# Layer 0's conditioning joined block by block, and group 0 transposed inside it

## What was changed

For layer 0's first eight blocks VectorE only copies the 256 columns out of PSUM; the bias, laid out as 128 x 16 columns by the host, is added once to the joined columns. Each pair of joins is issued right behind the next block, into PSUM bank 5. Group 0's four pairs of transposes, and the transposes of the spatial weights, are issued inside the loop over the blocks; ScalarE scales and shifts pairs 2 and 3 of group 0, VectorE pairs 0 and 1. The first projection waits for each pair by itself. VectorE normalises group 0 after block 3. GpSimd issues the first block of w_in behind the four rstd. The places at which the other parts are spread are moved, and in layer 1 a load of yT goes ahead of loads of x and of the rope table.

```diff
-        for part, lo, hi in ((gates, 25, 31), (part1, 40, 130), (part2, 141, 199), (part3, 199, 202), (part4, 232, 246)):
+        for part, lo, hi in ((gates, 25, 31), (part1, 40, 113), (part2, 122, 197), (part3, 197, 200), (part4, 232, 246)):
...
             for k in range(8):
+                if key == ("xb", 0) and k % 2 == 0:
+                    e.wait_ge(*P.emptied(("turn", 0, k // 2)))
                 i = e.matmul(out=P.f[z][:], lhsT=h[:, k, h0:h0 + 128], rhs=w[:, blk, k, :], start=k == 0, stop=k == 7)
...
-        for cb in range(8):
+        def join(cb):
+            e.wait_ge(*P.emptied(("ada", 0, cb)))
+            for ch in (2 * cb, 2 * cb + 1):
+                i = e.matmul(out=P.f[JOIN][:, 2 * ch:2 * ch + 2], lhsT=mod0[:, ch * 128:(ch + 1) * 128], rhs=sel[:, 256:258],
+                             start=True, stop=True)
+            return i
+
+        JOIN = P.take(("modT", 0), 5)[0]
+        ada(0, 0)
+        e.wait_ge(*C.at("sell", 0))
+        for cb in range(1, 8):
+            if cb == 4:
+                z, n = P.take("swT", 3)
...
             ada(0, cb)
-        modT_of(0, mod0)
...
+            join(cb - 1)
+            if cb == 5:
+                for j in range(4):
+                    e.wait_ge(*C.at("xn", j))
+                for kp in range(4):
+                    turn_pair(("turn", 0, kp), 4, xn, (2 * kp, 2 * kp + 1), 512, (6, 7, 2, 4)[kp])
+        join(7).then_inc(P.full[JOIN], 1)
...
+            if w == "turn" and k in ((0, 2), (0, 3)):
+                z, n = P.of((w,) + k)
+                e.wait_ge(*C.at("mods", (0, 0)))
+                e.wait_ge(*P.filled((w,) + k))
+                for i in range(2):
+                    ch = 2 * k[1] + i
+                    o = e.activation(out=hT[0][:, ch, :], in_=P.b[z][:, i * 512:(i + 1) * 512], func=AF.Identity,
+                                     scale=AB[0][:, 0, ch:ch + 1], bias=AB[0][:, 0, 8 + ch:9 + ch])
+                o.then_inc(P.free[z], 1)
...
+            if l == 0:
+                e.wait_ge(*C.at("abTl", 0))
+                e.tensor_tensor(out=ap(modT[0], 0, [[16, 2], [1, 16]]), in0=ap(P.f[z], 0, [[1, 2], [2, 16]]),
+                                in1=ap(abT, 0, [[0, 2], [1, 16]]), op=ALU.add).then_inc(P.free[z], 1)
...
         for cb in range(8):
-            ada(0, cb, mod0[:, cb * 256:(cb + 1) * 256])
-            if cb >= 4:
-                norm(cb - 4)
+            z, n = P.of(("ada", 0, cb))
+            e.wait_ge(*P.filled(("ada", 0, cb)))
+            e.tensor_copy(out=mod0[:, cb * 256:(cb + 1) * 256], in_=P.f[z][:, 0:256]).then_inc(P.free[z], 1)
+            if cb == 3:
+                for t in range(4):
+                    norm(t)
...
-            if s_ >= 4:
+            if s_ < 8:
+                return
+            if s_ >= 12:
...
-        x1_load(2)
-        x1_load(3)
         e.wait_ge(*C.at("syl", 2))
         e.wait_ge(*C.at("sye", 0))
         e.dma_start(out=yTg[1][:], in_=d_yT.ap()[:, :, 256:512]).then_inc(*C.landed("yl", 2, 1))
+        x1_load(2)
+        x1_load(3)
...
-                if k >= 3:
-                    for w_ in ("q0", "q1", "kv"):
-                        e.wait_ge(*P.emptied((w_, k - 3)))
-                    rope_load(k)
                 if k % 2 == 0 and k > 2:
...
+                if k >= 3:
+                    for w_ in ("q0", "q1", "kv"):
+                        e.wait_ge(*P.emptied((w_, k - 3)))
+                    rope_load(k)
```

More of the change, by code:

```diff
@@ L190, in build @@
     d_cc, d_ng, d_ngrow = din("cc", [128, 16]), din("ng", [128, 16]), din("ngrow", [2, D])
-    d_ident, d_sel = din("ident", [128, 128]), din("sel", [128, 258])
+    d_ident, d_sel, d_abT = din("ident", [128, 128]), din("sel", [128, 258]), din("ada_bT", [128, 16])
     d_ada_w, d_ada_b = din("ada_w", [2, 128, 12 * 2048]), din("ada_b", [2, 3 * D])
@@ L208, in build @@
     identF, identB, sel = M.t("identF", [128, 128]), M.t("identB", [128, 128], BF16), M.t("sel", [128, 258])
+    abT = M.t("abT", [128, 16])
     cc, ng, sc = M.t("cc", [128, 16]), M.t("ng", [128, 16]), M.t("sc", [128, 16])
@@ L339, in steps_1 @@
             part1 += [("co", (j, 0)), ("co", (j, 1)), ("cfin", j)]
-        part1 += [("adal", (1, ADA1[0])), ("adal", (1, ADA1[1]))]
+        part1 += [("scd", 1), ("adal", (1, ADA1[0])), ("adal", (1, ADA1[1]))]
         part2 = []
@@ L498, in ada @@
         def ada(l, cb):
-            z, n = take(("ada", l, cb))
+            z, n = P.take(("ada", l, cb), cb % 2) if l == 0 and cb < 8 else take(("ada", l, cb))
             st = stage_of(l, cb)
@@ L543, in weights, with turn_pair @@
             e.wait_ge(*C.at("wl", blk))
-        def turn_pair(key, j_of, xs, ks, nt):
-            z, n = take(key, (6, 7), 1)
+        def turn_pair(key, j_of, xs, ks, nt, bank=None):
+            z, n = take(key, (6, 7), 1) if bank is None else P.take(key, bank)
             e.wait_ge(P.free[z], n)
@@ L556, in pe @@
         e.wait_ge(*C.at("ident", 0))
-        for cb in range(8):
-            ada(0, cb)
-        modT_of(0, mod0)
[L560 to L566, removed]
+        def join(cb):
[10 more added lines that the diff above has]
+                z, n = P.take("swT", 3)
+                e.wait_ge(*C.at("consp", 3))
+                e.wait_ge(P.free[z], n)
+                for h in range(4):
+                    i = e.transpose(out=P.f[z][:, h * 128:(h + 1) * 128], in_=swf[:, h * 128:(h + 1) * 128], identity=identF[:])
+                i.then_inc(P.full[z], 1)
+                e.wait_ge(*C.at("identB", 0))
+            ada(0, cb)
+            join(cb - 1)
[5 more added lines that the diff above has]
+        join(7).then_inc(P.full[JOIN], 1)
         for w, k in S1:
+            if w == "turn" and k[0] == 0:
+                continue
             if w == "turn":
@@ L577, in pe @@
                 m, j = k // 4, k % 4
-                if j == 0:
+                if j == 0 and m > 0:
                     for kp in range(4):
@@ L840, in act @@
         for w, k in S1:
-            if w == "norm":
+            if w == "turn" and k in ((0, 2), (0, 3)):
[7 more added lines that the diff above has]
+                o.then_inc(P.free[z], 1)
+            elif w == "norm":
                 e.wait_ge(*C.at("xl", k))
@@ L992, in modT_of @@
             e.wait_ge(*P.filled(("modT", l)))
-            e.tensor_copy(out=ap(modT[l], 0, [[16, 2], [1, 16]]), in_=ap(P.f[z], 0, [[1, 2], [2, 16]])).then_inc(P.free[z], 1)
+            if l == 0:
+                e.wait_ge(*C.at("abTl", 0))
+                e.tensor_tensor(out=ap(modT[0], 0, [[16, 2], [1, 16]]), in0=ap(P.f[z], 0, [[1, 2], [2, 16]]),
+                                in1=ap(abT, 0, [[0, 2], [1, 16]]), op=ALU.add).then_inc(P.free[z], 1)
+            else:
+                e.tensor_copy(out=ap(modT[1], 0, [[16, 2], [1, 16]]), in_=ap(P.f[z], 0, [[1, 2], [2, 16]])).then_inc(P.free[z], 1)
             e.wait_ge(*P.emptied(("modT", l)))
@@ L1035, in dve @@
         for cb in range(8):
-            ada(0, cb, mod0[:, cb * 256:(cb + 1) * 256])
-            if cb >= 4:
-                norm(cb - 4)
+            z, n = P.of(("ada", 0, cb))
[4 more added lines that the diff above has]
+                    norm(t)
+                z, n = P.of("swT")
+                e.wait_ge(*P.filled("swT"))
+                e.tensor_copy(out=ap(swT, 0, [[1, 512]]), in_=P.f[z][:]).then_inc(P.free[z], 1)
         modT_of(0)
-        z, n = P.of("swT")
-        e.wait_ge(*P.filled("swT"))
-        e.tensor_copy(out=ap(swT, 0, [[1, 512]]), in_=P.f[z][:]).then_inc(P.free[z], 1)
         n_v = 0
@@ L1049, in dve @@
                     norm(7)
-            elif w == "turn":
+            elif w == "turn" and k not in ((0, 2), (0, 3)):
                 m, kp = k
@@ L1100, in dve @@
                     if cb == ADA1[0]:
-                        e.wait_ge(*P.filled(("co", 1, 1)))
-                        scd_of(1)
                         e.wait_ge(*C.at("wsx", 7))
@@ L1105, in dve @@
                     ada(1, cb, mod1[:, cb * 256:(cb + 1) * 256])
+            elif w == "scd":
+                e.wait_ge(*P.filled(("co", 1, 1)))
+                scd_of(1)
             elif w == "modT":
@@ L1307, in pool @@
         e.wait_ge(*C.at("zero", 0))
-        e.wait_ge(*C.at("aw", (0, 5)))
-        e.dma_start(out=ap(win, 3 * 4096, [[1, 4096]]), in_=d_win0.ap()[:, 3 * 4096:4 * 4096]).then_inc(*C.landed("wl", 3, 3))
         for w, k in S1:
@@ L1313, in pool @@
                 if k == 3:
+                    e.wait_ge(*C.at("aw", (0, 5)))
+                    e.dma_start(out=ap(win, 3 * 4096, [[1, 4096]]), in_=d_win0.ap()[:, 3 * 4096:4 * 4096]).then_inc(*C.landed("wl", 3, 3))
                     e.wait_ge(*C.at("aw", (0, 7)))
@@ L1441, in sp @@
         e.dma_start(out=sel[:], in_=d_sel.ap()).then_inc(*C.landed("sell", 0, 0))
+        e.dma_start(out=abT[:], in_=d_abT.ap()).then_inc(*C.landed("abTl", 0, 0))
         e.dma_start(out=ng[:], in_=d_ng.ap()).then_inc(*C.landed("consp", 0, 0))
@@ L1570 @@
 _TB = None
```

(3 more changed lines are left out.)

## What the kernel has to compute

```python
def adaln(cond, w, b):
    m = jax.nn.silu(cond) @ w + b
    return jnp.split(m, 3, axis=-1)
...
for layer in range(DEPTH):
    shift, scale, gate = adaln(c[:, None, :], ada_w[layer], ada_b[layer])
    shift_c, scale_c, gate_c = adaln(c_ctx, ada_w[layer], ada_b[layer])
    h = rms_norm(x, norm_g[layer]) * (1.0 + scale) + shift
    if layer % 2 == 0:      # mixer_ab: h @ w_in, spatial gating, Fourier mixing, @ w_out
        x = x + gate * mixer_ab(h, ...)
    else:                   # rotary, windowed attention with context keys and a sink
        x = x + gate * ((o * jax.nn.silu(g)) @ w_out)
return rms_norm(x, final_g)
```

## Baseline

| | before |
|---|---|
| time, median of 3 runs | 1258.03 us (1255.91 to 1258.9) |
| the profiled execution's own time | 1255.86 us |
| its span | 1253.5 us |
| TensorE busy | 1163.8 us (93%) |
| VectorE / ScalarE / GpSimd busy | 768.1 / 621.2 / 425.8 us |
| chain that ended last: TensorE / DMA | 80% / 7% |
| TensorE busy in 0 to 60 us | 26.2 us |
| TensorE busy in 60 to 90 us | 28.5 us |
| DMA share in 20 to 30 us, and in 50 to 90 us | 0.99, and 0.97 to 1.03 |

### One profiled run, no edit

One profiled execution on the slowest core, in us unless ns is written; L12 is line 12 of the kernel. 1 busy time (PEld: TensorE's weight loads), 2 busy tenths in 40 slices (PEclk: granted clock), 3 DMA queues, 4 the chain that ended last, 5 costly groups with the idle time before them and its releaser, 6 DMA issues.

```text
span 1253.5 us, 29669 instructions; the slowest of 8 cores (1242.7 to 1253.5 us)
## 1 busy us (share of the span) xinstructions
PE 1163.8 (93%) x9560; PEld 588.2 (47%) x9560; DVE 768.1 (61%) x1445; ACT 621.2 (50%) x828; POOL 425.8 (34%) x512
## 2 busy tenths in 40 slices
PE   2697989998999988879999999999999999999997
PEld 0443445543345457335454455454544454545553
DVE  0324465644444446547877777777777777778775
ACT  1013232331321136137667666676666666766785
POOL 0213255631454210124333334334343333332432
PEclk9998999998998999889999999999999999999999
DMA  8987443427774967300211112122121121112101
GB/s 275 200 196 212 154 133 95 136 83 233 233 253 99 186 164 259 140 22 4 89 54 66 61 54 90 37 70 73 37 90 54 42 84 54 60 67 71 37 19 68
DMA packets 61650, 136.51 MB, mean 109 GB/s; under 512 B 6080, under 2 KB 40384, under 8 KB 55744
## 3 DMA queue, kind: packets, MB, share of 16 engines
q1 hardware_dynamic: 50272, 114.67, 28.4%
q0 software_dynamic: 2016, 11.57, 5.6%
q10 hardware_dynamic: 9216, 8.39, 2.0%
HBM read 112.62 MB, written 33.55 MB: 117 GB/s over the span
## 4 chain that ended last, share of the span: by engine, by line
PE 80%; DMA 7%; issue 4%; DVE 3%; POOL 2%; SPq 2%; ACT 1%; ACTq 0%; POOLq 0%; DVEq 0%
PE p L769 22%; PE p L539 10%; PE p L756 9%; PE p L827 9%; PE p L793 7%; PE p L813 6%; PE p L531 5%; PE p L739 4%; DMA s_awstl<-ada_w 2%; DMA s_adab<-ada_b 2%; DMA xb_scratch<-s_xbo 2%; PE p L552 1%; PE p L506 1%; PE p L515 1%; DMA sgb_scratch<-s_sgo 1%
## 5 line engine op out<-in xcount | busy, mean ns | idle before, releaser
L964 ACT ACTIVATE s_PT<-p 128x1024 bf16<-128x1024 f32 x316 | 309.7, 1023 | 77.4 <-PE p L793 77.2
L769 PE MATMUL p<-s_winc,s_hTl 128*128 128x512 bf16 x1280 | 298.4, 380 | 0.0
L769 PEld LDWEIGHTS p<-s_winc,s_hTl 128*128 128x128 bf16 x1280 | 119.8, 98 | 143.8 <-issue 16.6
L539 PE MATMUL p<-s_hT,s_win 128*128 128x512 bf16 x768 | 179.4, 382 | 1.3 <-ACT s_sga L836 0.7
L531 PE MATMUL p<-s_win,s_hT 128*128 128x512 bf16 x512 | 126.8, 401 | 7.2 <-DVE s_hT L1012 4.7
L1413 POOL TENSOR_TENSOR s_og<-s_on,s_sgl 128x512 bf16<-128x512 f32 x64 | 102.7, 1605 | 65.3 <-DVE s_on L1273 48.7
L756 PE MATMUL p<-s_wout,s_yTg 128*128 128x512 bf16 x480 | 115.3, 384 | 6.3 <-DMA s_yTg<-yT_scratch 6.3
L827 PE MATMUL p<-s_wo,s_ogT 128*128 128x512 bf16 x512 | 120.6, 380 | 0.3 <-DVE s_sgl L1238 0.3
L1252 DVE TENSOR_TENSOR s_PT<-s_PT,s_maskb 128x1024 bf16<-128x1024 bf16 x124 | 115.1, 928 | 3.6 <-ACT s_PT L964 3.5
L1402 POOL TENSOR_TENSOR s_qr<-s_ra,s_rb 128x512 bf16<-128x512 f32 x64 | 87.9, 1373 | 84.5 <-DVE s_rb L1231 84.5
L539 PEld LDWEIGHTS p<-s_hT,s_win 128*128 128x128 bf16 x768 | 73.7, 98 | 90.6 <-issue 10.6
(11 more groups left out here) (167 smaller groups left out, 1729.2 us busy)
## 6 DMA issues: line engine op xcount, KB each, us to landing
s_xt<-x SPq DMA_DIRECT2D x32, 512.0 KB, 11.5
s_x1t<-x SPq DMA_DIRECT2D x32, 512.0 KB, 3.6
out<-s_x1t SPq DMA_DIRECT2D x32, 512.0 KB, 2.7
s_awst<-ada_w SPq DMA_DIRECT2D x12, 1024.0 KB, 13.4
s_awstl<-ada_w SPq DMA_DIRECT2D x12, 1024.0 KB, 6.7
s_yTg<-yT_scratch SPq DMA_DIRECT2D x15, 512.0 KB, 4.8
s_win<-w_in_ab POOLq DMA_DIRECT2D x5, 1024.0 KB, 18.5
s_winc<-w_in_c POOLq DMA_DIRECT2D x5, 1024.0 KB, 24.2
```

Source lines behind the costliest of these rows:

```text
L539: i = e.matmul(out=P.f[z][:, 0:nt], lhsT=win[:, blk, k, c * 128:(c + 1) * 128], rhs=h[:, k, :], start=k == 0, stop=k == 7)
L769: i = e.matmul(out=P.f[z][:], lhsT=hT1[k % 2][:, kk, :], rhs=winc[:, blk, kk, :], start=kk == 0, stop=kk == 7)
L964: e.activation(out=PT[i % NP][:], in_=ap(P.f[z], 0, [[1, 1024]]), func=AF.Exp, scale=0.125).then_inc(P.free[z], 1)
```

## Expected

The prediction took the serial front before the first projection as the bound where the change acts. Front 8, places 2 and yT 1.5 summed to 11.5 us off 1258.0, giving 1246.5 us, range 1240 to 1254.

## On the chip

The kernel now needs 0.66% less time.

| | before | after |
|---|---|---|
| time, median (lowest to highest) | 1257.97 us (1255.91 to 1258.9, 4 runs) | 1249.19 us (1248.92 to 1250.47, 4 runs) |
| ratio, with its 95% interval | | 0.9934 (0.9918 to 0.995) |
| span of the slowest core in the profiled execution | 1253.5 us | 1247.0 us |
| median of the 8 cores' spans | 1249.3 us | 1239.9 us |
| TensorE busy | 1163.8 us | 1165.6 us |

The kernel became 0.66% faster, 8.3 us of 1258. In some of the executions behind this document the cores of one die ran slower (up to 1443 us); the ratios leave these out and the plain medians hold them. Where the gain came from is not where the change looks largest. The table reads six milestones from the timelines of all 8 cores of each profiled execution and gives the median of the cores.

The account below looks back on a forecast made before the run.

Parts of the forecast that it names:

- The step for yT: Layer 1: yT's load goes ahead of x and rope loads; of TensorE's 6.3 us wait about 1.5 comes back.
- The step for the front: Serial front before the first projection: it starts at about 54.3 us, 8 us earlier, and most of that lasts.
- TensorE's queue behind block 5: Front, from 38.72 us: three blocks (5.8), four pairs of joins (3.5), group 0's transposes (3.9), together 13.2 us, ending at 51.9.
- its strongest way to a slower kernel: Projections wait for weights and stores on saturated DMA, denser layer 0 work costs about 5 us: 1263 us; slower 0.04.
- The step for the places: Layer 1's conditioning steps spread over 75 instead of 58 places: of 7.1 us of TensorE's weight waits about 2 return.

## Looking back

### Why the prediction was right in its sum and wrong in its terms

The time, 1249.2 us, lies in the range of 1240 to 1254 around the forecast of 1246.5, and it is faster. The terms that made the sum do not hold: that it came out near is luck, as their errors cancel.

**The main cause.** The measured 8 to 9 us are one changed order of two loads in SyncE's program in layer 1. With this alone put into the kernel before, the time was 0.9933 (0.9908 to 0.9959) of that kernel's, the whole gain; with this alone taken out of the kernel after it was 0.9994 (0.9976 to 1.0011), none. Before, SyncE stood some 13 us between the rope rows (rows of the rotation table) of block 3 and those of block 4, whose buffer VectorE had not yet freed, and so issued the load of yT for block 4 at 546.4 us, where the kernel after issues it at 534.8 (slowest cores of the two). TensorE then waited 6.28 us for it, and its next 16 matmuls of 512 columns took 6.35 us for 3.79.

**The step for yT failed.** The prediction said that of the 6.3 us wait about 1.5 would come back. All of it did, and 2.6 us of slow matmuls behind it. The load was not late by bandwidth: it landed 4.2 us after it was issued, in a stretch where the DMA share is 0.21. It was late by its issuer. The SyncE rows, two rope loads that span 13.88 us and the load of yT behind them, were in the profile of before, and reading them would have priced this at once: an issue 12 us earlier removes a wait of 6 whole. The granted clock was there too, 0.70 in 550 to 560 us, against 1.00 with the move alone. By the Trainium skill (TensorE: Matmul & The Clock Gate, What's actually happening) the array is throttled to 1.2 GHz by default, and activity releases it to 2.4 GHz; the trace agrees, with 8 matmuls at 3.57 us behind the gap and 1.90 without it.

**The step for the front was too small, and then too trusting.** The first projection was to start 8 us earlier; it started 11.7 us earlier (medians of the cores). The term mis-sized is TensorE's queue behind block 5: forecast at 13.2 us with 1.94 us for each block and 0.87 for two joins, it took 10.3 (38.0 to 48.3 on the slowest core), as the last blocks ran in 1.22 and 1.07 us and their joins in about 0.6. The durations were taken from the kernel before, where every one of these blocks ran slow. In the new order the clock rose around the last two; this is read from the durations alone, since the granted clock in the profile's rows is 1.00 for the slow blocks as for the fast ones. What raised it stays open: work without a gap is not the whole of it, as three blocks that followed each other without one from 20.4 to 28.9 us stayed at 1.93 and 1.94, and on all 8 cores the first fast block came behind group 0's 32 transposes.

Then the prediction let most of it last, since what follows is TensorE's work. It did not. With the shorter front alone the kernel took 0.9967 (0.9952 to 0.9983) of the time of before, 4.2 us for 11.7. What takes it first is shown: the DMA engines are full up to about 90 us, at a share of 0.98 to 1.02 after, whenever the front ends. A gate's store issued 11.7 us earlier released ScalarE only 3.7 us earlier, ScalarE waited 14.7 us for it, and group 1's transposes came 4.4 us earlier. The loss is complete there: group 1's first projection started at 105.8 to 107.4 us in the five executions with the shorter front and the tables where they were, for 110.2 and 109.9 without it, some 3.5 us earlier. With the loads of four tables queued later and nothing else changed the wait fell to about 10.7 us, group 1's transposes started at 91.5 us for 95.6, and the time was 0.9875 (0.9859 to 0.9892) of that of before, for the 0.9916 and 0.9934 of the kernel after. The prediction named this very mechanism, waits for weights and stores on full DMA engines, as its strongest way to a slower kernel, and gave a slower one 4%. It took about two thirds of the 11.7 us, and the yT move hid it. The Trainium skill (DMA: Bandwidth & Descriptors, Issuing engines are not separate DMA queues) says that DMAs started by the scalar, sync and GpSimd engines run on the same 16 DMA engines and interleave. The runs agree: GpSimd's table loads held back ScalarE's store, by some 4.7 us.

**The step for the places had the wrong sign.** Spreading layer 1's conditioning over 75 places was to return about 2 of 7.1 us of waits. The wait moved to an earlier place and stayed (mean of the cores 5.7 us before, 6.2 after). With the places of before put back the kernel after took 1244.9 us (0.9888 of the time of before, 0.9871 to 0.9906), less than with the new ones (0.9934 and 0.9916). The new places cost some 3 to 6 us, about what was left of the front. It is not lost in waits: from group 1's first projection to the attention TensorE's idle time is 34.3 to 35.5 us in the four executions with the new places and 33.2 to 35.3 in the four with the old, while its busy time for the same matmuls is 399.5 to 400.4 us for 396.7 to 398.2, at a granted clock of 0.950 to 0.953 for 0.958 to 0.963. The step that failed is the one that counted the waits alone. Why the new order lowers the clock is open.

So 8 + 2 + 1.5 = 11.5 was forecast, and the runs say about 4.2 for the front, a loss of 3 to 6 for the places, and 8.4 for yT (0.0067 of 1258): 7 to 10 in all, and measured were 8.3. The sum came out near because one term was more than five times too small and two were too good, one of them with the wrong sign.

### What to carry to other kernels

Look at the issuing queue itself before pricing a wait for a load: a load that stands behind another load's wait is late by its place in the program, and here moving it past returned the whole wait (6.3 us) and the slow matmuls after it (2.6). A stage that ends earlier passes the gain on only if everything that the next stage needs also comes earlier; where the DMA engines are full, first queue what isn't needed yet behind what is. If a stage grows and its waits don't, compare the busy time of the same instructions and the granted clock. A change of several parts with a plausible total wants each part run alone: here the kernel with all of the change but the new places was 4 to 6 us faster than the whole. And a milestone of one execution is known only to 2 or 3 us here, even as a median of eight cores.

### What the runs showed of the hardware

The level of TensorE's clock was worth more than expected in three places. The same 16 fp32 matmuls of a conditioning block took 1.93 or 1.94 us in the first six blocks and 1.07 in the last, on every core; work without a gap alone did not bring the faster ones, as blocks and joins that filled TensorE from 20.4 to 28.9 us stayed slow. A granted clock of 0.95 for 0.96 over some 430 us went with 2.4 us more busy time for the same matmuls. And one idle stretch of 6.3 us cost 2.6 us more in the 16 matmuls behind it. Issuing DMAs can itself stall: SyncE's rows show 2.9 us for the issue of a 2 KB load (vgT) at 13.2 us after, and 5.5 us for the same load before, with the DMA share at 0.84 for the first 20 us; loads behind such an issue are issued late, small as it is.
